# Four state copies moved from beside the prompt attention to behind the decode attention

## The chip, the cores and the metric

The kernel runs on one core of one Trainium2 chip. The metric is the device time of one execution in microseconds (us); a time of the kernel is the median of several runs. The profile shows one execution, taken by the hardware profiler.

The core has five engines with a program of their own each: PE (TensorE, matrix products and transposes), DVE (VectorE), ACT (ScalarE), POOL (GpSimd) and SP (SyncE). SP and POOL are used here mainly to start transfers (DMAs). SP's transfers appear in the profile as the hardware queue q1, POOL's as the software queue q0; both are carried by the same 16 DMA engines. Engines wait for each other through semaphores.

## The reference, cut to what matters

The reference computes one layer for a prompt of 512 tokens and for 8 decoding sequences of 4 new tokens each: projections, stick-breaking attention over a paged cache, dilated-window attention over a state of the last 2,048 rotated keys and values, an output product with a layer norm, and a product-key expert network (PEER) with a second layer norm. Among the ten outputs are the two updated window states of the decoding sequences:

```python
kc = jnp.concatenate([state_k_win, kd_s], axis=1)
vc = jnp.concatenate([state_v_win, vd_s], axis=1)
...
kc[:, n_buf + T - keep_s:], vc[:, n_buf + T - keep_s:]
```

With a state of 2,048 rows and 4 new rows, each output state is rows 4 to 2,047 of the old state followed by the 4 new rows. So 2,044 rows of 512 floats (2 KB) are copied from memory to memory for each of 8 sequences, for keys and for values: 16 copies of 4,088 KB. Nothing in the kernel reads what they write.

## The kernel before

Each part of the program is a function for one engine, appended to that engine's list by `part(...)`; the lists run in the order of the source. The work is cut into stages:

1. Projections of prompt and sample (PE line 405, until about 203 us). POOL writes the new keys and values out (lines 337 to 342).
2. Prompt attention, stick-breaking and then dilated, head by head, on PE, ACT and DVE, all in on-chip memory (lines 588 to 835). SP loads the counts and the first window of state keys. POOL issues the first `MOVED` of the 16 state copies whole, by `move_state` (line 571), after it has waited for the counts (line 597).
3. Decode attention of the 8 sequences (lines 940 to 1429). SP loads pages of keys and windows of the state, POOL loads pages of values (line 1171).
4. The output product of the sample, the first layer norm and the transposition of its result, h1 (lines 1450 to 1526). SP loads two norm rows, the expert keys and the first two blocks of the PEER query weights (wq, line 1456). POOL issues the rest of the state copies, each in `PIECES` = 4 pieces of 1,022 KB (lines 1459 to 1462).
5. PEER queries and top-16 selection (lines 1584 to 1683): PE multiplies by wq (line 1621), SP loads six further blocks of it (line 1588), ACT takes each block's high part (line 1635) and DVE its low part (line 1669).
6. Gate tables (lines 1787 to 1988): SP loads blocks of the expert table in advance (line 1794), PE turns them (line 1890). POOL issues two indirect loads once all five tiles have their experts (line 1834).
7. The expert products in a loop over turns (lines 2036 to 2334, PE lines 2117 and 2126), then the second layer norm and the output.

Stages 1 to 4 end with `end_stage` (line 253): every engine drains (line 259), counts up one semaphore, and waits until the count says that all the others have done so too. POOL leaves out its drain and its wait at stages 1 and 4 (`WITHOUT_POOL`). At the end of stage 2 SP clears 35 semaphores for later use (line 265), drains (line 266) and lets the others go (`await_cleared`, line 268).

POOL's program around the change is therefore: issue the whole copies, wait for two transfers of stage 1 (lines 600 and 601), `end_stage` of stage 2, the decode's value pages, `end_stage` of stage 3, issue the pieces, and wait for line 1832's condition. At the very end SP waits until all copies have landed (line 2374).

Of the kernel before, what the change touches and what calls it, by code (L numbers as in the profile page):

```python
# [164 lines left out]
def build(nc, x_prompt, x_sample, cache_k_sb, cache_v_sb, page_table, state_k_win, state_v_win,  # L165
# [4 lines left out]
    with ExitStack() as ctx:  # L170
# [390 lines left out]
        bias = small[:, 0:8]  # L561
        bias_ht = small[:, 8:40].rearrange("p (h t) -> p h t", h=H)

        MOVED, PIECES, STRIDE = 11, 4, 73

        def move_state(pool, n, piece=0, pieces=1):
            b = n // 2
# [1859 lines left out]
```

## Time and profile before

| what | value |
|---|---|
| median of 3 runs | 2296.3 us (2293.6 to 2296.58) |
| the profiled execution's own time | 2295.28 us |
| span of the profiled execution, first to last instruction | 2293.6 us |
| mean granted TensorE clock | 0.963 of full speed |
| busy share: PE, DVE, ACT, POOL | 92%, 64%, 39%, 21% |
| bytes moved by DMA | 570.07 MB |

The span is 1.7 us shorter than the execution's own time, and that is 1.0 us below the median of the runs. Busy shares are averages over stages with different limits, so they are read stage by stage. A granted clock of 1.00 is 2.4 GHz, one of 0.50 is 1.2 GHz.

### The profile page before, as it was taken

To read this page: it belongs to the slowest core of one execution; us is meant where nothing else is said; L and a number is where in the kernel's file an instruction comes from. 1 tells how busy PE (TensorE), PEld (TensorE's weight loads), DVE (VectorE), ACT (ScalarE), POOL (GpSimd) and SP (SyncE) were. 2 spreads that over 40 slices of the span, in tenths; PEclk is the share of its full clock that TensorE was granted. 3 is DMA by queue.
4 is the path that set the end of the run, shared out by engine and by line. 5 is a ranking of instruction groups with operands and counts; after the bars stand their busy time and mean duration, and the time that the engine had idled before them with its cause. 6 is when DMAs were issued, how large, how long until landed. Compare 5 with 4: busy or idle time off the path is not lost.

```text
span 2293.6 us, 37636 instructions
## 1 busy us (share of the span) xinstructions
PE 2111.5 (92%) x13465; PEld 1750.3 (76%) x13465; DVE 1458.0 (64%) x3055; ACT 892.1 (39%) x1335; POOL 478.7 (21%) x521
## 2 busy tenths in 40 slices
PE   7998995899887699989997999999999999999995
PEld 7997774544454599557686789899898988999894
DVE  4252431233343376899896777777877778777777
ACT  3223842444454322336464333333333333333332
POOL 0002010111222210000001443333333333333330
PEclk9999985999999799999998999999999999999998
DMA  4234986976696971234465999999989999999981
GB/s 127 88 94 166 331 273 236 345 265 223 236 332 215 312 241 38 98 101 159 155 255 224 349 339 311 317 320 315 308 306 313 319 317 310 307 309 319 319 283 67
DMA packets 240325, 570.07 MB, mean 249 GB/s; under 512 B 26604, under 2 KB 105101, under 8 KB 238547
## 3 DMA queue, kind: packets, MB, share of 16 engines
q1 hardware_dynamic: 157042, 295.68, 37.6%
q0 software_dynamic: 83168, 272.86, 34.2%
q8 instruction: 73, 1.20, 0.2%
q14 instruction: 42, 0.34, 0.0%
HBM read 529.73 MB, written 105.12 MB: 277 GB/s over the span
## 4 chain that ended last, share of the span: by engine, by line
PE 75%; DVE 9%; issue 6%; POOLq 3%; ACT 3%; DMA 3%; SPq 1%; POOL 1%; ACTq 0%; DVEq 0%
PE psum L2126 22%; PE psum L2117 17%; PE psum L405 8%; PE psum L1621 5%; PE psum L1900 5%; PE psum L2107 4%; PE psum L1923 3%; POOLq L259 3%; PE psum L1122 2%; PE psum L1011 2%; PE psum L1049 1%; PE psum L1022 1%; PE psum L1067 1%; DVE gate_table L1849 1%; DMA sample<-in_cache_v_sb_dram 1%
## 5 line engine op out<-in xcount | busy, mean ns | idle before, releaser
L2126 PE MATMUL psum<-expert_parts 128*128 128x512 f32 x2304 | 550.2, 394 | 0.8 <-DVE expert_parts L2245 0.8
L2126 PEld LDWEIGHTS psum<-expert_parts 128*128 128x128 f32 x2304 | 426.6, 188 | 87.3 <-DVE expert_parts L2245 1.8
L2117 PE MATMUL psum<-h_parts,expert_parts 128*128 128x384 f32 x2304 | 444.5, 341 | 2.9 <-DVE expert_parts L2240 1.5
L2117 PEld LDWEIGHTS psum<-h_parts,expert_parts 128*128 128x128 f32 x2304 | 403.1, 189 | 10.9 <-issue 1.8
L2187 ACT ACTIVATE expert_parts<-peer 128x1024 fp32r<-128x1024 f32 x128 | 135.8, 1061 | 360.9 <-PE psum L2126 319.7
L2240 DVE TENSOR_TENSOR expert_parts<-psum,expert_parts 128x512 fp32r<-128x512 f32 x192 | 132.8, 692 | 145.3 <-ACT expert_parts L2181 145.3
L2283 DVE SCALAR_TENSOR_TENSOR kept<-experts,kept 128x1024 f32<-128x1024 f32 x160 | 204.8, 1280 | 8.5 <-DVE kept L2273 3.0
L2092 POOL DMA_INDIRECT experts<-in_peer_v_dram,kept x160 | 183.3, 1146 | 70.1 <-issue 47.5
L1900 PE MATMUL psum<-h_whole,gate_table 128*128 128x384 f32 x512 | 180.1, 495 | 10.5 <-ACT gate_table L1952 10.5
L405 PE MATMUL psum<-projection_parts 128*128 128x256 f32 (+1 forms) x1440 | 173.6, 282 | 3.8 <-DVE projection_parts L511 3.8
L405 PEld LDWEIGHTS psum<-projection_parts 128*128 128x128 f32 (+1 forms) x1440 | 169.7, 174 | 5.9 <-issue 3.9
L2181 ACT ACTIVATE expert_parts<-psum 128x512 fp32r<-128x512 f32 x192 | 114.9, 599 | 147.1 <-PE psum L2107 140.5
L2087 POOL DMA_INDIRECT experts<-in_peer_u_dram,kept x96 | 95.3, 993 | 325.9 <-DVE experts L2267 191.2
L2245 DVE TENSOR_TENSOR expert_parts<-peer,expert_parts 128x1024 fp32r<-128x1024 f32 x128 | 155.9, 1218 | 0.0
L2087 POOL DMA_INDIRECT peer<-in_peer_u_dram,kept x62 | 79.8, 1287 | 360.0 <-DVE peer L2267 354.7
L1900 PEld LDWEIGHTS psum<-h_whole,gate_table 128*128 128x128 f32 x512 | 93.8, 193 | 67.1 <-issue 17.3
L2107 PE MATMUL psum<-kept,peer 128*128 128x128 f32 x768 | 115.7, 273 | 16.3 <-DVE expert_parts L2240 15.8
L1227 ACT ACTIVATE sample<-psum 128x512 f32<-128x512 f32 x128 | 75.3, 595 | 132.6 <-PE psum L1011 132.6
L2267 DVE SCALAR_TENSOR_TENSOR experts<-experts,kept 128x1024 f32<-128x1024 f32 x96 | 116.5, 1218 | 0.0
L2107 PEld LDWEIGHTS psum<-kept,peer 128*128 128x128 f32 x768 | 95.7, 141 | 24.0 <-DVE expert_parts L2240 17.0
L1979 ACT ACTIVATE gate_table<-psum 128x1024 f32<-128x1024 f32 x48 | 90.9, 1990 | 45.4 <-PE psum L1923 45.4
L1171 POOL DMA_DIRECT2D sample<-in_cache_v_sb_dram x128 | 68.9, 538 | 182.4 <-PE psum L1049 120.2
(288 smaller groups left out, 2935.0 us busy)
## 6 DMA issues: line engine op xcount, KB each, us to landing
peer<-in_peer_v_dram SPq DMA_DIRECT2D x128, 512.0 KB, 5.0
peer<-in_peer_u_dram SPq DMA_DIRECT2D x96, 512.0 KB, 5.4
attention<-in_cache_k_sb_dram SPq DMA_DIRECT2D x128, 256.0 KB, 5.2
sample<-in_cache_v_sb_dram POOLq DMA_DIRECT2D x128, 256.0 KB, 4.8
gates_dram<-gate_table SPq DMA_DIRECT2D x12, 2048.0 KB, 7.0
experts<-gates_dram SPq DMA_DIRECT2D x32, 768.0 KB, 6.6
out_dram<-in_state_k_win_dram POOLq DMA_DIRECT2D x6, 4088.0 KB, 45.4
out_dram<-in_state_v_win_dram POOLq DMA_DIRECT2D x5, 4088.0 KB, 56.8
```

Of the source, the lines that this page charges most:

```text
L405: last = pe.matmul(bank(u % 4)[0:r, 0:WC], lhsT=x_r[:, x, k, t * P:t * P + r], rhs=w_in_r[g % 2][:, y, k, :], start=(n == 1), stop=(n == 3 ...
L1900: last = pe.matmul(bank(6)[:, 0:ND], lhsT=early_t[e % 2][:, k, :], rhs=h1_f[:, k, :], start=(k == 0), stop=(k == KD - 1))
L2087: pool.indirect_dma_start(out=u_rows[p], out_offset=None, in_=peer_u, in_offset=index(q, p))\
L2092: pool.indirect_dma_start(out=v_rows[p], out_offset=None, in_=peer_v, in_offset=index(q - 1, p))\
L2107: last = pe.transpose(bank(7)[:, k % 4 * P:(k % 4 + 1) * P], u_sb[s][:, k * P:(k + 1) * P], ident)
L2117: last = pe.matmul(bank(6)[:, 0:ND], lhsT=u_t[s][:, a, k, :], rhs=h1_r[:, b, k, 0:ND], start=(k == 0 and n == 0), stop=(k == KD - 1 and n ...
L2126: last = pe.matmul(bank(2 * t + half), lhsT=weight[s][:, a, t * P:(t + 1) * P], rhs=v_r[s][:, b, half * 512:(half + 1) * 512], start=(firs ...
L2187: act.activation(v_r[s][:, 0, :], v_sb[s], ACT.Copy).then_inc(sem("v_high"), 1)
L2240: dve.tensor_tensor(u_t[s][:, 1, ks, :], bank(7).rearrange("p (k j) -> p k j", k=4), u_t[s][:, 0, ks, :], ALU.subtract).then_inc(sem("u_lo ...
L2245: dve.tensor_tensor(v_r[s][:, 1, :], v_sb[s], v_r[s][:, 0, :], ALU.subtract).then_inc(sem("v_low"), 1)
L2267: dve.scalar_tensor_tensor(u_rows[p], u_rows[p], 1.0, h1, ALU.mult, ALU.mult, accum_out=dots[:, p:p + 1])\
L2283: dve.scalar_tensor_tensor(y, v_rows[p], dots_act[:, p:p + 1], y, ALU.mult, ALU.add).then_inc(sem("added"), 1)
```

## The change

`MOVED` goes from 11 to 7. POOL issues 7 whole copies in stage 2 in place of 11. The other 4 (9 copies in place of 5) join those that are issued in stage 4, as pieces: 36 pieces of 1,022 KB in place of 20. The count in SP's last wait follows from the same constants: (7 + 36) x 16 in place of (11 + 20) x 16.

```diff
-        MOVED, PIECES, STRIDE = 11, 4, 73
+        MOVED, PIECES, STRIDE = 7, 4, 73
```

## Rows read from the trace of the kernel before

**Rows 1.** The chain that ended last, in order of time, from 200 us (start us, us, what).
```profile
211.35 7.37 POOL out_dram L571 x6
...
301.61 70.03 POOLq L259
```

**Rows 2.** Line 259, drains at the end of stage 2 (ns min/median/max, first and last start).
```profile
L259 POOLq DRAIN  x1: 70022/70022/70022, 301.6 to 301.6; - x1
...
L259 PEldq DRAIN  x1: 1462/1462/1462, 363.6 to 363.6; - x1
L259 ACTq DRAIN  x1: 784/784/784, 365.1 to 365.1; - x1
```

**Rows 3.** POOL's timeline around the whole copies (start us, us, what [idle before <-releaser]).
```profile
217.49 1.23 POOL L571 DMA_DIRECT2D out_dram<-in_state_v_win_dram  x1
299.67 1.22 POOL L571 DMA_DIRECT2D out_dram<-in_state_k_win_dram  x1 [80.95 <-issue]
```

**Rows 4.** Line 571's landing times: all copies; issued at 299.67; issued at 303.29 and 304.50.
```profile
DMA to landing us min/median/max: 9.8/28.3/81.5
...
DMA to landing us min/median/max: 18.7/18.7/18.7
...
DMA to landing us min/median/max: 56.8/61.9/66.9
```

**Rows 5.** Stretches of 2 us (busy time per engine, then granted clock, DMA share, GB/s).
```profile
370.00:372.00 2.00, 0.00 (x0) 0.00 (x0) 0.00 (x0) 0.00 (x0) 0.00 (x0) 0.60 0.08 31
...
400.00:402.00 2.00, 2.00 (x22) 1.10 (x23) 0.00 (x0) 0.60 (x1) 0.01 (x1) 0.72 0.85 335
```

**Rows 6.** Line 265, SP's clearing of semaphores (columns as in group 2).
```profile
L265 SPq EVENT_SEMAPHORE_RANGE_CLEAR  x35: 25/30/49, 371.7 to 374.1; - x35
```

**Rows 7.** PE's timeline: last work of stage 2, first of stage 3.
```profile
359.28 5.78 PE L824 MATMUL psum<-kept,prompt_attention 128*128 128x128 f32 x32 [0.59 <-DVE prompt_attention L797]
376.27 1.06 PE L1002 MATMUL psum<-attention 128*32 128x64 f32 x8 [11.20 <-DVE psum L1259]
```

**Rows 8.** Line 1067, PE's transposes of state keys, from 376 us and from 430 us.
```profile
L1067 PE MATMUL psum<-kept,state_keys x28: 421/421/478, 383.4 to 395.2; 128*128 128x128 f32 x28
...
L1067 PE MATMUL psum<-kept,state_keys x24: 272/272/329, 451.5 to 469.5; 128*128 128x128 f32 x24
```

**Rows 9.** POOL's timeline in stages 4 and 5, and its next work.
```profile
758.87 3.56 POOL L571 DMA_DIRECT2D out_dram<-in_state_v_win_dram  x4 [5.47 <-DVEq L259]
...
769.42 0.88 POOL L571 DMA_DIRECT2D out_dram<-in_state_k_win_dram  x1
816.73 2.64 POOL L571 DMA_DIRECT2D out_dram<-in_state_k_win_dram  x3 [46.43 <-issue]
819.37 3.50 POOL L571 DMA_DIRECT2D out_dram<-in_state_v_win_dram  x4
...
1117.35 2.84 POOL L1834 DMA_INDIRECT peer<-in_peer_u_dram,kept  x1 [294.48 <-DVE kept L1750]
```

**Rows 10.** Landing of the last three pieces before 770 us, and before 823 us.
```profile
DMA to landing us min/median/max: 40.6/41.1/46.8
...
DMA to landing us min/median/max: 19.6/22.3/26.4
```

**Rows 11.** Landing of the wq loads: the two of line 1456, the six of line 1588.
```profile
DMA to landing us min/median/max: 15.4/18.6/21.9
...
DMA to landing us min/median/max: 6.0/10.9/16.4
```

**Rows 12.** The last wq load's issue by SP, and ACT's read of it.
```profile
L1588 SPq DMA_DIRECT2D peer<-in_peer_wq_dram x1: 368/368/368, 859.2 to 859.2; - x1
...
883.40 1.91 ACT L1635 ACTIVATE wq_parts<-peer 128x2048 fp32r<-128x2048 f32 x1
```

**Rows 13.** SP's first early loads, and PE's first use of one.
```profile
859.63 69.27 SPq L1794 DMA_DIRECT2D kept<-in_peer_u_dram  x4
...
920.00 0.63 PE L1890 MATMUL psum<-kept 128*128 128x128 f32 x4 [0.26 <-issue]
```

## The prediction

> **What bounds the kernel now.** I read three views in this order: the chain that ended last, the timelines of the engines at the two places that the change touches, and the landing times of the transfers there.
>
> The chain runs almost everywhere through PE. The end of stage 2 is an exception. There it runs through POOL: six state copies are issued from 211.35 us on, later POOL drains at the stage's end, and that drain ends at 301.61 + 70.03 = 371.64 us [rows 1]. The other engines are done before that: the weight loader's drain ends at 363.6 + 1.46 = 365.1 us and ACT's at 365.1 + 0.78 = 365.9 us [rows 2]. So five engines' work ends at 365.9 us, and all of them wait 5.8 us for POOL.
>
> What is POOL waiting for? For landings. It issues the sixth copy at 217.49 us and the seventh only at 299.67 us [rows 3]. The sixth is the one that takes longest to land, 81.5 us, so it lands at 299.0 us [rows 4], 0.7 us before POOL goes on. The last of the five later copies is issued at 304.50 us and takes 66.9 us [rows 4]; it lands at 371.4 us, and the drain ends 0.2 us later. Both times POOL goes on as soon as everything it has issued has landed. In the stretch of 370 to 372 us the DMA share is already down to 0.08 [rows 5]: the transfers end there too.
>
> After the drain comes a part of fixed length. SP clears 35 semaphores, from 371.7 to 374.1 us [rows 6], and PE starts stage 3 at 376.27 us [rows 7]. It moves with the end of the stage.
>
> **The change part by part.**
>
> *Fewer copies in stage 2.* Seven copies remain. If POOL stalls as before, the seventh still waits until 299.67 us; it is then alone, and the first one after the stall took 18.7 us to land [rows 4], so POOL's drain ends by about 319 us. If POOL doesn't stall, seven copies at the pace of the six (211.35 to 299.0 us, 14.6 us each) end at 313.6 us. Either way POOL is done more than 46 us before ACT. The cover is the prompt attention itself; were it gone, the drain would be the end again. So the stage now ends with ACT at 365.9 us, and the term is 371.64 - 365.85 = **-5.8 us**. POOL's issue time, about 1.2 us for each copy left out [rows 3], is inside its wait and is worth nothing.
>
> *What stands behind the drain.* The semaphore clearing, the masks' loads and the first transposes follow from the end of the stage with the same durations: 0. No transfer is under way across the boundary in either kernel, so nothing is left that would start late relative to the rest.
>
> *The clock at the start of stage 3.* PE's last work of stage 2 ends at 359.28 + 5.78 = 365.06 us and its next starts at 376.27 us [rows 7]. A granted clock of 0.60 in the stretch of 370 to 372 us [rows 5] means that it fell from 2.4 to 1.2 GHz near 370.4 us, 5.4 us after PE stopped; in the stretch of 400 to 402 us it is rising again (0.72). With the change PE starts at 376.27 - 5.8 = 370.5 us, after a gap of 5.4 us: just about where the clock fell. It then has 1.06 us of work and waits again. I take the same low clock until the same point of the work, so 0. The bounds come from the 28 transposes of line 1067: 421 ns each now, 272 ns at the high clock [rows 8]. All of them at the high clock would be 28 x 0.15 = 4.2 us less, with the rest of PE's work before 401 us some 6 us. In the other direction a step of the clock that comes a few transposes earlier or later gives or takes up to 1.7 us (11 transposes).
>
> By the Trainium skill ("TensorE: Matmul & The Clock Gate", Part 1) PE falls to the half clock after an idle window and comes back only after a busy one. By that rule the remaining gap and the wait after its first piece of work would still bring the low clock, so the sum would be the same -5.8 us, and a high clock through the start of stage 3 would not be expected. The trace agrees so far as the clock does fall in this gap, 5.4 us after PE stops.
>
> *Sixteen more pieces in stage 4.* POOL now issues 36 pieces. Before, it issued 13 of them from 758.87 us on, stalled for 46.4 us, and issued 7 more at 816.73 us [rows 9]. The last of the first 13 landed at 769.42 + 46.8 = 816.2 us, the last of the 7 at 822.0 + 26.4 = 848.4 us [rows 10]. That is 57.4 / 13 = 4.4 and 31.7 / 7 = 4.5 us for each piece, with the wq loads beside them. After the change there will be a second stall and a third batch: 13, 13 and 10. All begins 5.8 us earlier, at 753.1 us, and 36 x 4.5 us put the end at about 915 us (estimate from these two batches). Three things could wait for it.
>
> First, POOL itself. Behind the stalled issues stand only the two indirect loads of line 1834, which wait until 1117.35 us for the gate tables' input [rows 9]: 200 us of cover, 0.
>
> Second, the wq loads of SP, on which PE's queries depend. The last one is issued at 859.2 us and ACT reads it at 883.40 us [rows 12]: 24.2 us of slack; it now shares the DMA engines with the pieces. Loads that shared them before took up to 21.9 us when two were issued together with others, and at most 16.4 us singly [rows 11]. Both are within the slack: 0, and the cover is 24.2 us. For each microsecond beyond it a load would delay PE by one.
>
> Third, the early loads of the gate stage. The first is issued at 859.63 us and first used at 920.00 us [rows 13]: 60 us of slack against landings of about 20 us at worst: 0. The final wait for all copies is reached more than 1,300 us after the last one lands: 0.
>
> *Sum.* -5.8 + 0 + 0 = -5.8 us. The span goes from 2293.6 to 2287.8 us, the profiled execution from 2295.28 to 2289.5 us. The median of the runs lies 1.0 us above the profiled execution, so the median becomes 2296.3 - 5.8 = **2290.5 us**, 0.25% less.
>
> **The rivals.**
>
> *A, the forecast (0.75):* the stage ends on ACT, everything behind moves up by 5.8 us. Speaks for it: both of POOL's waits end with a landing.
>
> *B, the clock doesn't fall (0.08):* PE's shorter gap is filled before the clock falls and the start of stage 3 runs at 2.4 GHz. For it: the gap would end within 0.1 us of the point where the clock fell. Against it: one microsecond of work and another wait follow. It gives another 4.2 to 6 us, so 2284 to 2286 us.
>
> *C, no gain (0.11):* the boundary keeps its length, because POOL's drain is not set by the copies that are left, or because something in stage 3 that I don't see takes the 5.8 us back. Against it: the two landings, 0.7 and 0.2 us before POOL goes on, and the lack of transfers across the boundary. It gives 2296 us.
>
> *D, slower (0.06):* the pieces hold up the wq loads. It decides from the point where a load lands more than 24.2 us after its issue. The last four loads would meet the two later batches; at 30 us each they would cost 4 x 5.8 = 23 us, less the 5.8 us gained: 2314 us. For it: the slowest landing, 21.9 us, is only 2.3 us short of that point, and the late loads, which landed in 6 us at best, now all meet the pieces. Against it: beside 7 or 13 pieces a single load never took more than 16.4 us.
>
> **How the numbers follow.** This kernel's three runs spread over 3 us, so a change of 0.2% (4.6 us) is about what a measurement can tell from none. Within A the time is 2290.5 us with 1.7 us for the clock's steps and 1.5 us for the runs, so 2287.3 to 2293.7 us; A alone falls short of 4.6 us in about one of five. The range that leaves out no more than 2 in 10 takes in this, the nearer half of B and the side of C that noise brings near: 2285.5 to 2294.5 us. Faster: 0.60 from A and 0.08 from B, 0.68. The same: 0.15 from A and 0.10 from C, 0.25. Slower: D and 0.01 from C, 0.07.
>
> **What would show each step.** In the profile after: POOL's drain at line 259 ends before 325 us, ACT's near 366 us, and the clearing of semaphores starts there and not at 371.7 us; PE's gap at the boundary is about 5.4 us in place of 11.2 us. POOL issues pieces in three batches, the last landing between 900 and 920 us, with PE's queries (line 1621) going on without a gap. The stages from 376 us on last as long as before. The prediction is wrong if ACT's reads of the later wq loads (line 1635) wait for their landing, if the drain at line 259 ends near 371 us again, or if stage 3 becomes longer by what stage 2 saved.

## The result: the gain is twice as large as predicted

Median after the change: 2283.77 us (2281.85 to 2285.96, 5 runs). The kernel before, beside it: 2295.24 us (2292.53 to 2296.58, 5 runs). The ratio is 0.995, with a 95% interval of 0.9938 to 0.9962. That is 11.5 us less where 5.8 us were predicted, and it lies outside the predicted range, on the fast side. The profiled execution after took 2283.45 us, with a span of 2281.7 us, 11.9 us shorter than before.

**The boundary, after.** POOL's timeline around the whole copies, to be read beside [rows 3]:

```profile
211.69 1.30 POOL L571 DMA_DIRECT2D out_dram<-in_state_k_win_dram  x1 [2.62 <-DMA prompt_attention<-in_count_prompt_dram]
...
217.83 1.23 POOL L571 DMA_DIRECT2D out_dram<-in_state_v_win_dram  x1
299.48 1.22 POOL L571 DMA_DIRECT2D out_dram<-in_state_k_win_dram  x1 [80.42 <-issue]
```

Line 259, drains at the end of stage 2, as in [rows 2] (ns min/median/max, first and last start):

```profile
L259 POOLq DRAIN  x1: 16315/16315/16315, 299.5 to 299.5; - x1
```

Line 265, SP's clearing of semaphores, as in [rows 6]:

```profile
L265 SPq EVENT_SEMAPHORE_RANGE_CLEAR  x35: 25/30/49, 361.0 to 363.5; - x35
```

PE's timeline across the boundary, as in [rows 7]:

```profile
346.35 1.28 PE L750 MATMUL psum<-kept,prompt_attention 128*128 128x128 f32 x10 [2.29 <-ACT prompt_attention L773]
...
350.49 3.46 PE L736 MATMUL psum<-attention,prompt_attention 128*128 128x64 f32 x20 [0.68 <-DVE prompt_attention L797]
354.53 5.61 PE L824 MATMUL psum<-kept,prompt_attention 128*128 128x128 f32 x32 [0.59 <-DVE prompt_attention L797]
365.60 1.06 PE L1002 MATMUL psum<-attention 128*32 128x64 f32 x8 [5.46 <-DVE psum L1259]
```

Stretches around the boundary, as in [rows 5] (busy time of PE, its weight loads, DVE, ACT and POOL, then granted clock, DMA share, GB/s):

```profile
346.00:352.00 6.00, 4.97 (x42) 4.90 (x43) 0.42 (x1) 1.44 (x2) 0.00 (x0) 0.97 0.00 0
352.00:358.00 6.00, 5.41 (x27) 5.23 (x27) 0.42 (x1) 1.80 (x3) 0.00 (x0) 0.50 0.00 0
358.00:364.00 6.00, 2.14 (x17) 1.90 (x16) 0.22 (x2) 2.66 (x5) 0.00 (x0) 0.96 0.00 0
364.00:366.00 2.00, 0.40 (x4) 0.40 (x5) 1.73 (x4) 0.00 (x0) 0.35 (x2) 0.82 0.40 80
366.00:372.00 6.00, 0.66 (x7) 0.42 (x4) 1.80 (x6) 2.53 (x4) 0.00 (x0) 0.50 0.91 306
```

POOL stalls as before (80.42 us), issues one copy, and its drain ends at 299.5 + 16.3 = 315.8 us. Nothing waits for it. The clearing follows ACT's last work and PE's gap is 5.46 us, not 11.20 us. But the clearing starts at 361.0 us, not near 366 us: PE begins its last transposes 4.75 us earlier than before, so the attention itself ended earlier. Its tail ran at the half clock only in the middle of these stretches (0.50 from 352 to 358 us). Before, it ran at the half clock nearly throughout (0.53):

```profile
346.00:364.00 18.00, 15.74 (x74) 15.43 (x75) 0.85 (x2) 4.68 (x7) 0.00 (x0) 0.53 0.92 308
```

Of the 10.7 us by which the clearing moved, 5.8 us are the wait that the prediction removed, and 4.9 us it doesn't explain.

In the chain by engine, POOL's queue (POOLq, its drain) had 3% of the span before; now it has 0%:

```profile
PE 80%; DVE 9%; ACT 4%; DMA 2%; issue 2%; SPq 1%; POOL 0%; POOLq 0%; ACTq 0%; DVEq 0%
```

**The pieces, after.** POOL's timeline in stages 4 and 5, as in [rows 9]:

```profile
745.43 3.56 POOL L571 DMA_DIRECT2D out_dram<-in_state_v_win_dram  x4 [5.48 <-DVEq L259]
...
803.86 2.64 POOL L571 DMA_DIRECT2D out_dram<-in_state_k_win_dram  x3 [46.97 <-issue]
...
856.67 1.76 POOL L571 DMA_DIRECT2D out_dram<-in_state_v_win_dram  x2 [41.40 <-issue]
858.43 3.51 POOL L571 DMA_DIRECT2D out_dram<-in_state_k_win_dram  x4
861.94 3.51 POOL L571 DMA_DIRECT2D out_dram<-in_state_v_win_dram  x4
```

Landing of the last two pieces, and of the six wq loads of line 1588, as in [rows 10, 11]:

```profile
DMA to landing us min/median/max: 27.1/28.8/30.6
...
DMA to landing us min/median/max: 9.3/13.1/15.3
```

ACT's eight reads of wq (line 1635), idle time before them and what ended it:

```profile
  DMA peer<-in_peer_wq_dram: 3.1, 1
  DVEq L259: 0.8, 1
```

Stretches beside the pieces (columns as above):

```profile
810.00:850.00 40.00, 40.00 (x276) 38.34 (x275) 29.20 (x154) 10.27 (x16) 5.28 (x7) 1.00 1.02 356
850.00:890.00 40.00, 40.00 (x279) 38.34 (x278) 26.12 (x146) 10.76 (x17) 8.77 (x10) 1.00 0.96 316
890.00:900.00 10.00, 10.00 (x69) 9.67 (x68) 6.32 (x44) 1.48 (x3) 0.00 (x0) 1.00 0.19 71
```

Three batches, the last landing at 864.6 + 30.6 = 895 us. The DMA engines are full until about 890 us, and PE is busy for 40.00 of 40 us beside them. ACT's one wait of 3.1 us is for the first block (before, it was 2.9 us); no later block keeps it waiting.

### The profile page after: what moved, and what is told of

The parts are those of the page before. It is cut to its first block, busy times and chain, and to the rows that moved or that the text cites. A ratio compares the mean times of both kernels' runs of the same rounds, so it can differ in the third digit from the quotient of the medians.

```text
span 2281.7 us, 37648 instructions
## 1 busy us (share of the span) xinstructions
PE 2109.0 (92%) x13465; PEld 1747.0 (77%) x13465; DVE 1456.8 (64%) x3055; ACT 891.7 (39%) x1335; POOL 495.1 (22%) x533
## 4 chain that ended last, share of the span: by engine, by line
PE 80%; DVE 9%; ACT 4%; DMA 2%; issue 2%; SPq 1%; POOL 0%; POOLq 0%; ACTq 0%; DVEq 0%
PE psum L2126 22%; PE psum L2117 17%; PE psum L405 8%; PE psum L1621 5%; PE psum L1900 5%; PE psum L2107 4%; PE psum L1923 3%; PE psum L1122 2%; PE psum L1011 2%; PE psum L1049 1%; PE psum L1022 1%; PE psum L1067 1%; DVE gate_table L1849 1%; PE psum L724 1%; DMA sample<-in_cache_v_sb_dram 1%
## 5 line engine op out<-in xcount | busy, mean ns | idle before, releaser
L2117 PEld LDWEIGHTS psum<-h_parts,expert_parts 128*128 128x128 f32 x2304 | 403.1, 189 | 10.9 <-issue 1.8
L2092 POOL DMA_INDIRECT experts<-in_peer_v_dram,kept x160 | 189.7, 1185 | 70.1 <-issue 47.5
L2087 POOL DMA_INDIRECT experts<-in_peer_u_dram,kept x96 | 95.8, 998 | 318.3 <-DVE experts L2267 184.1
```

The source lines that it names most:

```text
L2087: pool.indirect_dma_start(out=u_rows[p], out_offset=None, in_=peer_u, in_offset=index(q, p))\
L2092: pool.indirect_dma_start(out=v_rows[p], out_offset=None, in_=peer_v, in_offset=index(q - 1, p))\
L2117: last = pe.matmul(bank(6)[:, 0:ND], lhsT=u_t[s][:, a, k, :], rhs=h1_r[:, b, k, 0:ND], start=(k == 0 and n == 0), stop=(k == KD - 1 and n ...
```

## The experiments

**Theory H (hidden end):** the end of the attention and the end of POOL's drain vary from execution to execution, each by itself (two separate draws). In the kernel before only the later one is seen. The profile of before paired a late attention with an early drain, so 5.8 us is the small end of what the drain usually hid. **Rival L:** the copies under way slow the attention's tail, and part of the gain is a faster attention. **Rival P:** the gain comes from the stages behind, where the pieces are. **Rival S:** the boundary gave 5.8 us and the rest came from elsewhere.

**e1, e2, e3: how many copies on either side.** e1 moves one copy in place of four; e2 keeps eleven beside the attention and makes copies 7 to 10 a second time behind the decode, so it has 36 pieces; e3 keeps seven and leaves copies 7 to 10 out, so it has 20 pieces and part of two outputs stays unwritten. The count in SP's last wait is changed to match (not shown).

```diff
e1, e3:
-        MOVED, PIECES, STRIDE = 11, 4, 73
+        MOVED, PIECES, STRIDE = 10, 4, 73    (e1; 7 in e3)
e2 (e3: MOVED + 4):
-            for n in range(MOVED, 2 * DB):
+            for n in range(MOVED - 4, 2 * DB):
```

> Ten copies beside the prompt attention, six in pieces behind the decode. Theory H (hidden end): in the profiled execution of before the attention's last heads ran at the low clock, so its end at 365.9 us was a late draw, and the drain hid that; without the drain the stage ends with the attention, wherever the clock puts it. Then four copies after the stall drain by about 361 us, the stage ends at about 361 us or with the attention, and the time is 2284 to 2288 us. Theory L (load): copies under way slow the attention's last heads; with ten they are under way to the end, so only the boundary's 5.8 us are gained: 2289 to 2291 us.

> Stage 2 as before with eleven copies, stage 4 as after with 36 pieces: copies 7 to 10 are made twice, whole and then in pieces. H: as before, 2293 to 2297 us, since the pieces are hidden and the drain is back. Rival P (part of the gain comes from the stages behind, where the pieces are): 2289 to 2291 us. If the pieces cost something, over 2298 us.

> Stage 2 as after with seven copies, stage 4 as before with 20 pieces: copies 7 to 10 are left out. H: as after, 2282 to 2286 us. P: 2289 to 2291 us.

Measured beside one another, with the kernel before at 2300.67 us (2294.58 to 2306.63, 17 runs): e1 2283.92 us (0.9934, 0.9921 to 0.9947), e2 2298.45 us (0.9993, 0.9983 to 1.0003), e3 2286.26 us (0.9936, 0.9924 to 0.9949). So the 16 pieces cost nothing that shows (e2), without them nothing more is gained than in e1 (e3), and the whole gain is there as soon as one copy leaves (e1). P falls.

The expected times were absolute ones, from a kernel before of 2295 us; here it takes 2300.67 us, so only the comparison beside it counts. Taken as they stand, e1 and e3 miss H's ranges by 0.1 and 0.3 us, and e2 passes the 2298 us that it named for a cost of the pieces, though it is not slower than the kernel before.

Drains of POOL at the end of stage 2 in e1, then in e2:

```profile
L259 POOLq DRAIN  x1: 58071/58071/58071, 306.1 to 306.1; - x1
```

```profile
L259 POOLq DRAIN  x1: 70905/70905/70905, 303.5 to 303.5; - x1
```

With ten copies the drain ends at 364.2 us, 1.6 us before ACT in that profile; with eleven at 374.4 us, 10.3 us after it.

**e4: eleven copies, but POOL does not drain at the end of stage 2.** It counts up with a small write in place of the drain, and the copies run on into stage 3.

```diff
-            eng.drain().then_inc(over, 1)
+            if eng is nc.gpsimd and stage[name] == 2:
+                eng.memset(small[:, 380:381], 0.0).then_inc(over, 1)
+            else:
+                eng.drain().then_inc(over, 1)
```

> Eleven copies as before, but POOL counts up at the end of stage 2 with a small memset in place of its drain, so nothing waits for the landings; the last copies run into stage 3. H: the stage ends with the attention, 2283 to 2287 us, up to 2 us more if the last copies delay stage 3's first loads. L: the attention's last heads stay slow, 2289 to 2291 us. If the drain is not the wait at all: 2294 to 2297 us.

Measured beside the three above: 2289.27 us (2285.28 to 2292.25), 0.9952 (0.9938 to 0.9966). With every copy issued where it was, leaving out the drain alone gains 11.4 us (7.8 to 14.3 us by the interval). It stays 5.4 us short of e1, and 0.3 us above the range expected; the copies now run beside stage 3's first loads. DVE's timeline there, at its wait for the last of the masks' loads:

```profile
375.33 0.41 DVE L1272 TENSOR_TENSOR sample<-sample,kept 32x256 f32<-32x256 f32 x1 [3.58 <-DMA sample<-in_count_fresh_dram]
```

The same wait is 1.50 us after the change, and stage 3 (from SP's first load at line 942 to its first load of stage 4) takes 386.4 us against 380.3 to 385.7 us in all other profiles. The wait accounts for 2.1 us; where the rest goes isn't shown.

**e5, e6: one further profile of either kernel**, unchanged, on another chip than e1 to e4.

> The kernel before once more, unchanged, for a second draw of its boundary. H: the drain ends after the attention again, at 371 to 378 us, and the attention's end (ACT's last copy of line 834) falls somewhere between 360 and 366 us. If the one profile was typical in both, 365.9 and 371.6 us come back within 0.5 us.

> The changed kernel once more, unchanged. H: the attention ends between 360 and 366 us, not always at 360.9 us, and the clearing of semaphores follows it; the time moves with it within 2282 to 2288 us. L: 361 us again, since fewer copies are under way.

One time each: 2301.2 us before, 2287.14 us after. POOL's timeline and drain in e5:

```profile
305.20 1.21 POOL L571 DMA_DIRECT2D out_dram<-in_state_k_win_dram  x1 [85.70 <-issue]
```

```profile
L259 POOLq DRAIN  x1: 73733/73733/73733, 307.1 to 307.1; - x1
```

The same program's stall is 4.75 us longer than in [rows 3], its drain 3.7 us longer than in [rows 2], and it ends at 380.9 us: 9.2 us later than in the profile that the prediction read, and past the 371 to 378 us that were expected. PE's gap at the boundary is 21.55 us there, and 5.46 us in e6. ACT's end is at 364.8 us in e5 and at 363.7 us in e6. So both ends do move from execution to execution, and H's premise holds.

**e7, e8: the tail of the attention with the clock kept up**, in the kernel before and after. Twenty spare products of 256 columns, whose results nothing uses, fill PE's waits in the last two heads; the cut shows eight of them.

```diff
+            def spare(n):
+                for _ in range(n):
+                    pe.matmul(bank(3)[:, 0:BANK // 2], lhsT=ident, rhs=sq[:, 0:BANK // 2], start=True, stop=True)
...
                 for qb in range(KB):
+                    if h >= H - 2:
+                        spare(1)
```

> Before, with 20 spare products of 256 columns (results unused) in PE's waits of the last two heads, so that its clock stays high there. H: the attention ends at 357 to 361 us, but the drain still sets the boundary, so the time is that of before, ratio 0.998 to 1.002. If the attention's end matters in before: 2 to 6 us faster.

> After, with the same 20 spare products. H: now nothing hides the attention's end, so an end at 357 to 361 us in place of 361 to 366 us shows in the time: 2 to 5 us faster than after on this chip, and less spread. If the clock is not what moves the attention's end: as after or up to 4 us slower, for the spare products.

e7: 2300.17 us, 1.0007 (0.9997 to 1.0017); e8: 2287.23 us, 0.9947 (0.9932 to 0.9962); the kernel before 2298.83 us. In e7 the tail's stretches show the full clock:

```profile
346.00:352.00 6.00, 6.00 (x39) 5.44 (x37) 0.00 (x0) 1.62 (x2) 0.00 (x0) 1.00 1.03 348
352.00:358.00 6.00, 6.00 (x43) 5.56 (x42) 0.43 (x1) 0.00 (x0) 0.00 (x0) 1.00 1.02 315
358.00:364.00 6.00, 5.27 (x45) 4.88 (x43) 0.42 (x1) 3.69 (x8) 0.00 (x0) 1.00 0.96 333
```

Yet ACT ends at 364.3 us in both, not at 357 to 361 us as expected: the spares filled PE (6.00 of 6 us) and cost about what the clock gave. That e7 is no faster fits H; that e8 isn't either may only say that the spares were too many. The pair decides nothing.

**e9, e10, e11: how much does the drain hide?** This is the test by itself. 22 spare products ahead of PE's last transposes delay the attention's end, in the kernel before (e9) and after (e10); e11 is the changed kernel beside them.

```diff
             weigh(H - 1)
+            spare(22)
```

> The kernel before, with 22 spare products of 256 columns (0.46 us each in the profile with spares, so some 10 us) ahead of TensorE's last transposes of the attention: they delay the attention's end and nothing else. Theory H (the attention's end and the drain's end are two separate draws, and the drain's is typically 10 to 13 us later): nearly all is hidden behind the drain, the time is 0 to 2.5 us above that of the kernel before (ratio 0.999 to 1.001). Rival S (the drain is 5.8 us later, as the one profile of before has it, and the rest of the gain came from elsewhere): 5.8 us are hidden and the other 4.3 are lost, ratio about 1.002. Rival P (the gain came from the stages behind, the drain hid nothing): all 10 us are lost, ratio about 1.0045.

> The changed kernel with the same 22 spare products. No drain lies over the attention's end any more, so on every theory the delay should show in full: 8 to 10 us above the changed kernel of the same call, that is about the time of the kernel before (ratio 0.998 to 1.000 to it). If it is less than 5 us, something other than the drain still covers the attention's end, and theory H has its cover wrong.

> The changed kernel once more, beside the two delayed ones. Theory H: what it gains is the drain's end less the attention's end on this chip, 10 to 13 us, ratio 0.9943 to 0.9957, and its times lie closer together than those of the kernel before, since no landing ends the stage. Rival S: 5.8 us, ratio 0.9975.

Kernel before 2295.25 us (2291.89 to 2299.23, 23 runs); e9 2296.59 us, 1.0008 (0.9997 to 1.0019); e10 2295.61 us, 0.9998 (0.999 to 1.0007); e11 2284.4 us, 0.996 (0.9946 to 0.9974). PE's timeline in e9, then in e10 (each spare product makes two records, so 22 are 44):

```profile
356.49 11.84 PE L730 MATMUL psum<-kept 128*128 128x256 f32 x44
368.16 3.66 PE L829 MATMUL psum<-kept,prompt_attention 128*128 128x128 f32 x32
377.98 1.06 PE L1007 MATMUL psum<-attention 128*32 128x64 f32 x8 [6.16 <-DVE psum L1264]
```

```profile
354.45 12.04 PE L730 MATMUL psum<-kept 128*128 128x256 f32 x44
366.33 3.66 PE L829 MATMUL psum<-kept,prompt_attention 128*128 128x128 f32 x32
375.73 1.06 PE L1007 MATMUL psum<-attention 128*32 128x64 f32 x8 [5.74 <-DVE psum L1264]
```

The spares take 12 us, and the transposes behind them run 2 us shorter than in the profile after (3.66 for 5.61 us), so the end is 10 us later. Without the drain this costs 2295.61 - 2284.4 = 11.2 us, a little over the 8 to 10 us expected. With it, it costs 2296.59 - 2295.25 = 1.3 us (-0.7 to 4.4 us by e9's interval). The drain thus hid some 9.9 of these 11.2 us; a delay of 11.2 us can't show more than that.

P expected a loss of 10 us for e9, and falls. S expected 4.3 us for it (1.002), which lies at the edge of e9's interval, and a gain of 5.8 us for e11 (0.9975), just outside that of e11. Against S these runs alone are weak. What speaks against it is e4, where nothing but the drain is gone and at least 7.8 us are gained. The expectation that e11's times lie closer together than those of the kernel before failed: they spread over 8.4 us (2281.98 to 2290.34), the others over 7.3 us.

In e9's profile POOL's drain ends at 302.8 + 70.5 = 373.3 us, and the clearing still starts with it:

```profile
L265 SPq EVENT_SEMAPHORE_RANGE_CLEAR  x35: 25/30/49, 373.4 to 375.9; - x35
```

**e12: fewer spares in the changed kernel**, six in the last head's waits and five at the start of stage 3.

```diff
 at the last head:  +spare(1)  ...  +spare(4)  ...  +spare(1)
 behind the first transposes of stage 3:
+            for _ in range(5):
+                pe.matmul(bank(4)[:, 0:BANK // 2], lhsT=ident, rhs=sq[:, 0:BANK // 2], start=True, stop=True)
```

> The changed kernel with a few spare products in TensorE's gaps of the last head's weighing (six, each where TensorE waits anyway) and five at the start of the next stage, to see whether the fall of the granted clock in the attention's tail can be kept away at less cost than with twenty. Theory H: nothing covers the attention's end any more, so what the clock gives back shows: 2 to 5 us faster than the changed kernel if the clock stays up, no change or 1 us slower if the spares cost as much as they save, as with twenty. Rival L (copies under way set the tail): no change.

2283.46 us (2279.61 to 2286.51), 0.9943 (0.9929 to 0.9956): 0.9 us below e11, and the two intervals overlap. The tail's clock rose (0.72, 1.00 and 0.92 in the three stretches from 346 us), but stage 3 still began at the half clock: its first 28 transposes take 421 ns each, as in [rows 8]. Neither e8 nor e12 beats the changed kernel by what can be measured.

**e13, e14: L by itself.** Ten copies run up to the attention's end but hardly delay it; seven have long landed. Both on one chip.

> Ten copies beside the prompt attention and 24 pieces behind the decode, on one chip with the changed kernel. Theory H (the length of the attention's tail is a draw that the copies don't set; ten copies land close to the attention's end): 0 to 3 us above the changed kernel, and no more than the drain's lateness over the attention's end in the profile. Rival L (copies under way while the tail runs make it longer, which is a share of the gain): 3 us or more above the changed kernel even where POOL's drain ends before ACT's, and the tail at the half clock longer in every profile with ten.

> The changed kernel beside it, with no copy under way after 320 us. Theory H: 10 to 13 us below the kernel before, and level with ten copies or up to 3 us below. Rival L: 3 us or more below ten copies.

Kernel before 2299.68 us (2296.96 to 2302.81, 11 runs); e13 2284.84 us, 0.9936 (0.9923 to 0.9949); e14 2285.11 us, 0.9931 (0.9917 to 0.9945). They are level, but the 3 us that L named would still lie within the two intervals. In e14, with no transfer under way, the tail is as slow as it was in the profile of before:

```profile
346.00:364.00 18.00, 15.70 (x75) 15.39 (x76) 0.85 (x2) 4.79 (x7) 0.00 (x0) 0.53 0.00 0
```

L as it was put falls: with ten copies, under way in the tail at a DMA share of 0.64 (e1) and 0.39 (e13), the gain is whole, where L expected only the boundary's 5.8 us for e1, and e14's late end needs no copy. The expectation for e14's gain (10 to 13 us) was passed: 14.6 us on this chip.

**The two ends in every profile without spares.** POOL's drain: line 259. ACT's end: the end of line 834, or line 259's ACT drain. Clock: the mean granted clock of 346 to 364 us. All times are in us.

| profile | copies | clock | ACT's end | drain's end |
|---|---|---|---|---|
| after | 7 | 0.81 | 360.9 | 315.8 |
| e11 | 7 | 0.81 | 361.4 | 316.2 |
| e6 | 7 | 0.62 | 363.7 | 318.3 |
| e2 | 11 | 0.62 | 364.1 | 374.4 |
| e3 | 7 | 0.62 | 364.3 | 318.9 |
| e5 | 11 | 0.62 | 364.8 | 380.9 |
| e1 | 10 | 0.53 | 365.7 | 364.2 |
| e13 | 10 | 0.53 | 365.8 | 359.7 |
| e14 | 7 | 0.53 | 365.8 | 318.5 |
| before | 11 | 0.53 | 365.9 | 371.6 |
| e4 | 11 | 0.53 | 366.1 | none |

The attention's end goes with the clock of its tail. It also lies later on average beside more copies: 365.4 us in the six profiles with ten or eleven, 363.2 us in the five with seven, and both profiles at 0.81 have seven. So few profiles don't settle it; that copies under way account for some 2 us of the tail, a small part of L, stays open.

With eleven copies the drain ended at 371.6, 373.3 (e9), 374.1 (e7), 374.4 and 380.9 us. The median of these is 374.1 us, that of ACT's ends in the table 364.8 us, 9.3 us less, and the lowest drain belongs to the profile that the prediction read. Read within one profile, as the prediction did, the drain's lateness is 5.8 us (before), 10.3 us (e2) and 16.1 us (e5).

## Why the prediction was right in its mechanism and wrong in its size

**What bounds the boundary: right.** POOL's drain ended stage 2, and POOL waits for landings. After, its drain ends at 315.8 us (forecast: before 325), ACT ends the stage, and PE's gap is 5.46 us (forecast: 5.4).

**The term 371.64 - 365.85 = -5.8 us: this step failed.** The mechanism is right and the size is not. It is a difference of two ends read from one execution [rows 1, 2]. ACT's end was taken as fixed ("the stage now ends with ACT at 365.9 us") and so was the drain's. The runs showed 360.9 to 366.1 us for the one and 371.6 to 380.9 us for the other. The profile of before had a late attention (clock 0.53 in the tail) and the earliest drain of five. What the runs showed for the term is some 10 us: 9.9 us by the delay (e9 with e10 and e11), 9.3 us between the medians, at least 7.8 us by e4. The whole gain in timed runs of the changed kernel is 11.5 us (the result), 10.9 us (e11) and 14.6 us (e14).

Why it is larger on some chips was not tested, but the record has a trace of it. Where the kernel before took 2299 to 2301 us (e1 to e8, e13, e14), POOL's stall behind the first six copies lasted 81.1 to 85.9 us; where it took 2295 us (before, after, e9 to e12), 80.4 to 81.8 us. The ranges overlap a little. The profile that the prediction read belongs to the quicker landings; what the drain hides where they are slower wasn't measured by a delay.

The range named 1.7 us for the clock's steps and 1.5 us for the runs inside A, and nothing for the two ends.

A further 1.1 us of the 6.7 us by which the time was missed (2290.5 for 2283.77 us) is the start of the sum: the median of before was 2296.3 us in three runs and is 2295.24 us in five.

The later of two ends hides the spread of the earlier, and part of that spread was there to be read: the prediction read the clock of the gap behind the attention, but not that of the attention's tail, where PE's last 32 transposes took 5.78 us [rows 7]; at the full clock they take 3.66 us (e9).

**Between the two profiles.** The clearing and the masks' loads come 10.7 us earlier. Stage 3 takes 381.5 us for 384.3 before, so another 2.8 us, and from stage 4 to the end it is 1536.5 us for 1535.0. These add up to the span's -11.9 us. Stage 3's length ranges from 380.3 to 384.3 us in five profiles with eleven copies and a drain, and from 381.5 to 384.8 us in seven profiles with seven or ten copies and no spares, so the 2.8 us are no more than executions differ by. From stage 4 on, six profiles with 20 pieces took 1533.0 to 1535.4 us (mean 1534.6), eight with 36 took 1533.5 to 1537.4 us (mean 1535.7): the pieces may cost 1 us, which e2's times don't confirm. That stays open.

**The clock at the start of stage 3: right (0), and B is refuted.** The time lies near B's, but not by B's mechanism. PE stops at 360.14 us; in the stretches of 364 to 366 and 366 to 372 us the granted clock is 0.82 and 0.50, so it fell again in the gap, and the first of line 1067's transposes still take 421 ns.

**Sixteen more pieces: right (0), but for that open 1 us.** Three batches of 13, 13 and 10, as forecast. The end came at 895 us, not 915: it began 7.7 us earlier than forecast, and a piece took 150 / 36 = 4.2 us, not 4.5. The wq loads landed in at most 15.3 us, against a slack of 24.2 us, so D's condition was never near. The early loads (847.30 us, first used at 907.67 us) kept their 60 us.

**C** is refuted by the result itself.

## What to carry to other kernels

When a wait is removed, the stage ends with what the wait had hidden, and one profile shows one draw of either end: the size of the gain is a difference of two draws, and its range is theirs. Here the end set by landings ranged over 9.3 us in five profiles, the end of the compute over 5.2 us in eleven. To measure what a wait hides, delay the hidden side by a known amount in both versions: what it costs less where the wait is there was hidden. The delay must be longer than what it is to measure; here it was hardly that.

## What the runs showed of the hardware

POOL's stall behind its first six copies of 4,088 KB, which are the same in every run here, took 80.95 us in one execution of the kernel before and 85.70 us in another (80.4 to 85.9 us over all profiles), and its drain behind five further copies 70.0 to 73.7 us.

PE's granted clock fell in the attention's tail although PE was busy most of the time: in the profile after, 4.97 of 6 us from 346 to 352 us, and the clock was 0.50 from 352 to 358 us. How long it stayed low differed between executions of one program (0.53, 0.62 or 0.81 on average), and the attention's end went with it, over some 5 us. By the Trainium skill ("TensorE: Matmul & The Clock Gate", "A second HAM failure mode: psum-queue depth-cycling") short idle times between groups of products, in another kernel, came often enough to make the clock go back and forth. The trace agrees in kind: PE's waits ahead of the fall are 2.29 and 0.68 us long, and the clock comes back to 0.96 from 358 us on. In e7, where spare products fill such waits, it stayed at 1.00.
